# Layer norm over channels behind a depthwise convolution: sums on four column tiles, with values shifted by the mean of half of the channels

### Which function is being tuned?

```python
u = h @ w_pw1 + b_pw1
a, gate = jnp.split(u, 2, axis=-1)
u = a * jax.nn.sigmoid(gate)
z = conv_depthwise_causal(u, w_dw, width=31) + b_dw
mu = jnp.mean(z, axis=-1, keepdims=True)
var = jnp.mean(jnp.square(z - mu), axis=-1, keepdims=True)
z = (z - mu) * lax.rsqrt(var + 1e-6) * ln_g + ln_b
z = jax.nn.silu(z)
return z @ w_pw2 + b_pw2
```

### Which lines change?

The first four tiles of `z` are summed over channels in the middle of the second round, on four column tiles of TensorE, a channel tile on each; a second matmul with ones joins the four. ScalarE turns the result into `shift`, minus the mean of these 512 channels. VectorE adds it to tiles 0 to 3, between its held taps, and TensorE adds it into the accumulators of tiles 4 to 7 through the identity. ScalarE squares tiles 0 to 3 in the round, and TensorE begins the sums of `z` and of the squares before it adds the last held taps. Behind the convolution, ScalarE squares tiles 4 and 5 and VectorE 6 and 7; TensorE finishes both sums, and the variance is the mean of the squares less the square of the mean. Centring is no longer ahead of the squares: tiles 0 and 1 are centred ahead of the variance, tile 2 during the root, and 3 to 7 behind the reciprocal, in the loop that scales the tiles. GpSimd's additions are gone.

```diff
--- GpSimd
-                        if n == pw1_tiles + NWT:
-                            pool.wait_ge(z_ready, 2)
-                            nc.gpsimd.tensor_tensor(z_sum, z[:, 0, :], z[:, 1, :], ALU.add).then_inc(z_summed, 1)
-                            for c in (2, 3):
...
--- ScalarE
-            for first, n in ((0, 4), (4, 2)):
-                act.wait_ge(conv_mm, first // 4 + 1)
-                for c in range(first, first + n):
-                    nc.scalar.activation(z[:, c, :], ps[:, c, :], ACT.Identity,
-                                         bias=par[:, B_DW + c:B_DW + c + 1]).then_inc(z_ready, 1)
-            for c in range(KT):
-                act.wait_ge(centred, c + 1)
+            act.wait_ge(conv_mm, 1)
+            for c in range(4):
+                nc.scalar.activation(z[:, c, :], ps[:, c, :], ACT.Identity,
+                                     bias=par[:, B_DW + c:B_DW + c + 1]).then_inc(z_ready, 1)
+            act.wait_ge(half_mm, 1)
+            nc.scalar.copy(sums, ps[:, 0, :]).then_inc(half_ready, 1)
+            act.wait_ge(shift_mm, 1)
+            nc.scalar.activation(shift, ps[:, 1, :], ACT.Copy, scale=-2.0 / (BLK * D)).then_inc(shift_ready, 1)
+            for c in range(4):
+                act.wait_ge(shifted, c + 1)
                 nc.scalar.activation(z_squares[:, c, :], z[:, c, :], ACT.Square).then_inc(squared, 1)
-            act.wait_ge(var_mm, 1)
-            nc.scalar.activation(ln_root, ps[:, 3, :], ACT.Sqrt, bias=eps, scale=1.0 / D).then_inc(lnroot_ready, 1)
+            act.wait_ge(conv_mm, 2)
+            for c in (4, 5):
+                nc.scalar.activation(z[:, c, :], ps[:, c, :], ACT.Identity,
+                                     bias=par[:, B_DW + c:B_DW + c + 1]).then_inc(z_ready, 1)
+            for c in (4, 5):
+                act.wait_ge(z_ready, c + 1)
+                nc.scalar.activation(z_squares[:, c, :], z[:, c, :], ACT.Square).then_inc(squared, 1)
+            act.wait_ge(sums_mm, 2)
+            nc.scalar.copy(square_sums, ps[:, 2, :]).then_inc(squares_ready, 1)
+            act.wait_ge(mean_mm, 1)
+            nc.scalar.activation(ln_root, ps[:, 4, :], ACT.Square, scale=1.0 / (BLK * D)).then_inc(mean_square, 1)
+            act.wait_ge(var_ready, 1)
+            nc.scalar.activation(ln_root, ln_scale, ACT.Sqrt, bias=eps).then_inc(lnroot_ready, 1)
--- TensorE
+            def sum_channels(bank, tiles, first, begin, end):
+                for g in range(4):
+                    last = nc.tensor.matmul(ps[32 * g:32 * g + 32, bank, :], ones[:, 0:BLK], tiles[:, first + g, :],
+                                            start=begin, stop=end, tile_position=(0, 32 * g))
+                return last
...
                 for n in range(WIDTH - HELD[m]):
+                    if m == 1 and n == 5:
+                        pe.wait_ge(z_ready, 4)
+                        sum_channels(0, z, 0, True, True).then_inc(half_mm, 1)
+                    if m == 1 and n == 8:
+                        pe.wait_ge(half_ready, 1)
+                        nc.tensor.matmul(ps[:, 1, :], ones, sums, start=True, stop=True).then_inc(shift_mm, 1)
...
+                if m == 1:
+                    pe.wait_ge(shift_ready, 1)
+                    for c in range(4):
+                        for r in range(4):
+                            rows, cols = square(r, r)
+                            nc.tensor.matmul(ps[square(r, c)[1], 4 * m + r, :], const[rows, C_EYE:C_EYE + BLK],
+                                             shift[rows, :], start=False, stop=False, tile_position=(32 * r, 32 * c))
+                    pe.wait_ge(squared, 4)
+                    sum_channels(0, z, 0, True, False)
+                    sum_channels(2, z_squares, 0, True, False)
                 pe.wait_ge(held_ready, 4 * m + 4)
...
-            parts = ((z_sum, z_summed, 3), (z[:, 4, :], z_ready, 5), (z[:, 6, :], zv_ready, 1),
-                     (z[:, 5, :], z_ready, 6), (z[:, 7, :], zv_ready, 2))
-            for n, (part, ready, count) in enumerate(parts):
-                pe.wait_ge(ready, count)
-                last = nc.tensor.matmul(ps[:, 2, :], ones, part, start=(n == 0), stop=(n == len(parts) - 1))
-            last.then_inc(mean_mm, 1)
-            for c in range(KT):
-                pe.wait_ge(squared, c + 1)
-                last = nc.tensor.matmul(ps[:, 3, :], ones, z_squares[:, c, :], start=(c == 0), stop=(c == KT - 1))
-            last.then_inc(var_mm, 1)
+            pe.wait_ge(z_ready, 6)
+            pe.wait_ge(zv_ready, 2)
+            sum_channels(0, z, 4, False, True).then_inc(sums_mm, 1)
+            pe.wait_ge(squared, 6)
+            pe.wait_ge(squared_v, 2)
+            sum_channels(2, z_squares, 4, False, True).then_inc(sums_mm, 1)
+            pe.wait_ge(sums_ready, 1)
+            nc.tensor.matmul(ps[:, 4, :], ones, sums, start=True, stop=True).then_inc(mean_mm, 1)
+            pe.wait_ge(squares_ready, 1)
+            nc.tensor.matmul(ps[:, 5, :], ones, square_sums, start=True, stop=True).then_inc(var_mm, 1)
             pe.wait_ge(u_ready, KT)
-            stay_awake(4, 5)
+            stay_awake(6, 5)
--- VectorE
                     for k in range(HELD[m]):
+                        if m == 1 and pair == 1 and k == 8:
+                            dve.wait_ge(shift_ready, 1)
+                            for c in range(4):
+                                V.tensor_tensor(z[:, c, :], z[:, c, :], shift, ALU.add).then_inc(shifted, 1)
...
-            dve.wait_ge(mean_mm, 1)
-            for c in range(KT):
-                V.scalar_tensor_tensor(out=z[:, c, :], in0=ps[:, 2, :], scalar=-1.0 / D, in1=z[:, c, :],
+            for c in (6, 7):
+                dve.wait_ge(zv_ready, c - 5)
+                V.tensor_tensor(z_squares[:, c, :], z[:, c, :], z[:, c, :], ALU.mult).then_inc(squared_v, 1)
+            dve.wait_ge(sums_mm, 1)
+            V.tensor_copy(sums, ps[:, 0, :]).then_inc(sums_ready, 1)
+            def centre(c):
+                V.scalar_tensor_tensor(out=z[:, c, :], in0=ps[:, 4, :], scalar=-1.0 / (BLK * D), in1=z[:, c, :],
                                        op0=ALU.mult, op1=ALU.add).then_inc(centred, 1)
+            def scale_z(c):
+                dve.wait_ge(centred, c + 1)
+                V.tensor_tensor(z[:, c, :], z[:, c, :], ln_scale, ALU.mult).then_inc(zn_ready, 1)
+            dve.wait_ge(mean_square, 1)
+            centre(0)
+            centre(1)
+            dve.wait_ge(var_mm, 1)
+            V.scalar_tensor_tensor(out=ln_scale, in0=ps[:, 5, :], scalar=1.0 / (BLK * D), in1=ln_root,
+                                   op0=ALU.mult, op1=ALU.subtract).then_inc(var_ready, 1)
+            centre(2)
             dve.wait_ge(lnroot_ready, 1)
             link.done(V.reciprocal(ln_scale, ln_root))
-            def scale_z(k):
-                V.tensor_tensor(z[:, k, :], z[:, k, :], ln_scale, ALU.mult).then_inc(zn_ready, 1)
             scale_z(0)
             scale_z(1)
             for k in range(KT):
+                if k + 3 < KT:
+                    centre(k + 3)
                 dve.wait_ge(hThi_ready, 2 * KT + k + 1)
```

More of the change, by code:

```diff
@@ L190, in program @@
         ln_root, ln_scale = sig[:, 0, :], sig[:, 1, :]
-        z_sum = area_c[:, 5120:5632]
+        sums, square_sums = area_c[:, 5120:5632], area_c[:, 5632:6144]
+        shift = sig[:, 1, :]
         held = [z[:, 4:8, :], ring[:, 2, 0:2048].rearrange("p (c s) -> p c s", c=4)]
@@ L252, in program @@
         act_head, dve_head, dve_norm = sem("act_head"), sem("dve_head"), sem("dve_norm")
-        diag_ready, held_ready, conv_mm, zv_ready, z_summed = (
-            sem(n) for n in ("diag_ready", "held_ready", "conv_mm", "zv_ready", "z_summed"))
-        sig_ready, u_ready, z_ready, mean_mm, centred, squared, var_mm, lnroot_ready, zn_ready, \
+        diag_ready, held_ready, conv_mm, zv_ready, half_mm, half_ready, shift_mm, shift_ready, shifted, squared_v, sums_mm, sums_ready, squares_ready, mean_square = (
+            sem(n) for n in ("diag_ready", "held_ready", "conv_mm", "zv_ready", "half_mm", "half_ready", "shift_mm", "shift_ready", "shifted", "squared_v", "sums_mm", "sums_ready", "squares_ready", "mean_square"))
+        sig_ready, u_ready, z_ready, mean_mm, centred, squared, var_ready, var_mm, lnroot_ready, zn_ready, \
             zh_ready, pw2_mm, x2_added, pad_zero, dve_conv = (
-                sem(n) for n in ("sig_ready", "u_ready", "z_ready", "mean_mm", "centred", "squared", "var_mm",
+                sem(n) for n in ("sig_ready", "u_ready", "z_ready", "mean_mm", "centred", "squared", "var_ready", "var_mm",
                                  "lnroot_ready", "zn_ready", "zh_ready", "pw2_mm", "x2_added", "pad_zero",
@@ L454, in _ @@
                     for n in range(pw1_tiles + 2 * TILES):
-                        if n == pw1_tiles + NWT:
-                            pool.wait_ge(z_ready, 2)
```

(5 more changed lines are left out.)

### Where does the old version spend its time?

One profiled execution on the slowest core, in us unless ns is written; L12 is line 12 of the kernel. 1 busy time (PEld: TensorE's weight loads), 2 busy tenths in 40 slices (PEclk: granted clock), 3 DMA queues, 4 the chain that ended last, 5 costly groups with the idle time before them and its releaser, 6 DMA issues. The chain is left out here.

```text
span 1678.1 us, 38818 instructions
## 1 busy us (share of the span) xinstructions
PE 1441.4 (86%) x16208; PEld 937.4 (56%) x16209; DVE 493.3 (29%) x1197; ACT 458.6 (27%) x802; POOL 355.8 (21%) x291
## 2 busy tenths in 40 slices
PE   7999999999988889877688599989998887789882
PEld 6868678686645455434344388556554543455451
DVE  4222112221342122111021589943421221112124
ACT  4242422424312222221122332154122221122222
POOL 3434244342101011000001255511010100011100
PEclk9999999999999999989898799999999998999996
DMA  9212122121579999999999521036399999999995
GB/s 364 101 51 100 51 101 101 51 100 50 241 326 429 428 429 426 429 429 428 428 428 427 206 101 51 10 141 254 120 427 428 428 428 428 429 428 429 428 428 214
DMA packets 39319, 473.81 MB, mean 282 GB/s; under 512 B 6396, under 2 KB 6604, under 8 KB 10848
## 3 DMA queue, kind: packets, MB, share of 16 engines
q1 hardware_dynamic: 34512, 464.42, 66.3%
q0 software_dynamic: 4608, 8.41, 1.3%
q10 hardware_dynamic: 144, 0.17, 0.0%
HBM read 462.48 MB, written 14.68 MB: 284 GB/s over the span
## 5 line engine op out<-in xcount | busy, mean ns | idle before, releaser
L797 PE MATMUL ps<-ring,hgT 128*32 128x256 f32 x4160 | 259.9, 401 | 88.6 <-DMA ring<-w_gu 65.9
L433 POOL TENSOR_TENSOR w_lo<-ring,w_hi 128x512 fp32r<-128x512 f32 x176 | 236.4, 1346 | 368.5 <-ACT w_hi L509 365.6
L448 POOL DMA_INDIRECT y_dram<-area_c,idx_s x96 | 94.4, 984 | 762.8 <-ACT area_c L546 736.0
L797 PEld LDWEIGHTS ps<-ring,hgT 128*32 128x32 f32 x4160 | 144.1, 114 | 196.0 <-DMA ring<-w_gu 78.3
L509 ACT CAST w_hi<-ring 128x512 fp32r<-128x512 f32 x176 | 108.8, 623 | 346.5 <-PE ps L698 346.3
L1132 DVE TENSOR_TENSOR a_e<-sg_e,ps 128x128 f32<-128x128 f32 x94 | 27.1, 288 | 586.0 <-ACT sg_e L541 586.0
L738 PE MATMUL ps<-area_a,block_rows 128*32 128x256 f32 x3136 | 196.5, 392 | 2.3 <-DVE block_rows L1010 2.3
L738 PEld LDWEIGHTS ps<-area_a,block_rows 128*32 128x32 f32 x3136 | 111.7, 115 | 73.4 <-issue 17.2
L810 PE MATMUL ps<-ring,aT_e 128*32 128x256 f32 x2080 | 125.7, 382 | 16.3 <-DMA ring<-w_down 7.4
L541 ACT ACT_TABLE_LOAD x94 | 120.6, 1283 | 32.3 <-DVE wts L1126 30.7
L696 PE MATMUL ps<-w_hi,hT_hi 128*128 128x512 f32 x320 | 125.0, 391 | 2.9 <-DVE hT_lo L1311 2.9
(11 more groups left out here) (205 smaller groups left out, 1748.4 us busy)
## 6 DMA issues: line engine op xcount, KB each, us to landing
ring<-w_gu SPq DMA_DIRECT2D x88, 2048.0 KB, 31.4
ring<-w_down SPq DMA_DIRECT2D x44, 2048.0 KB, 34.4
area_c<-w_gu SPq DMA_DIRECT2D x20, 2048.0 KB, 30.9
area_b<-w_gu SPq DMA_DIRECT2D x20, 2048.0 KB, 34.4
hT<-w_down SPq DMA_DIRECT2D x20, 2048.0 KB, 35.1
ring<-w_pw SPq DMA_DIRECT2D x6, 2048.0 KB, 11.6
ring<-w_qk SPq DMA_DIRECT2D x4, 2048.0 KB, 8.9
ring<-w_v SPq DMA_DIRECT2D x4, 2048.0 KB, 7.9
```

The source lines that it names most:

```text
L433: nc.gpsimd.tensor_tensor(w_lo[:, place, :], ring[:, s, at:at + 512], w_hi[:, place, :].bitcast(F32), ALU.subtract).then_inc(lo_ready, 1)
L448: pool.indirect_dma_start(y_dram[l], bass.IndirectOffsetOnAxis(ap=idx_s[:, b:b + 1].bitcast(U32), axis=0), y_out[:, b, :], None, bounds_ch ...
L797: last = nc.tensor.matmul(ps[32 * g:32 * g + 32, 2, 0:256], hgT[:, n * (KT // 2) + k, :], gate_up[n][:, k, :, g * P:(g + 1) * P], start=(n ...
```

### What were the times without the change?

| | |
|---|---|
| time, median of 3 runs | 1678.91 us (1678.75 to 1679.73) |
| profiled execution | 1679.98 us, span 1678.1 us |
| PE busy | 1441.4 us (86%) |
| DVE busy | 493.3 us (29%) |
| ACT busy | 458.6 us (27%) |
| POOL busy | 355.8 us (21%) |
| DMA | 473.81 MB, mean 282 GB/s |

### What happened to the run time?

The kernel needs nearly the same time, 0.26% less.

The changed kernel takes 1675.08 us (median of 20 runs, 1673.44 to 1680.27) against 1679.19 us (median of 20 runs beside it): a ratio of 0.9974, with a 95% interval from 0.9967 to 0.9981. That is 4.4 us faster. The profiled execution has a span of 1673.5 us against 1678.1.

A forecast was written before the change was run, and what follows sets the result against it. VectorE's held taps were taken to end the convolution, followed by one chain to the second product. 6.9 us won up to the reciprocal, less 2 to 2.6 given back, made about 4.3 net: 1674.8 us, range 1671.8 to 1678.6.

The forecast's parts named there:

- the shorter chain: Between the convolution and the second pointwise product: the reciprocal ends near 1102.0 instead of 1108.93, 6.9 us won.
- TensorE's filled wait: At the convolution's end: TensorE's additions, some 4.5 us, just fit its wait; last held matmuls run faster than 2.02 us.
- The failed step: At the convolution's end: VectorE's held taps, with four shifts of 0.69 us, end it at 1090.3, 1.8 to 2 us later.
- The give-back: In the second pointwise product: VectorE's third operation a tile delays the fifth weight tile; TensorE waits 2 to 2.6 us.
- the expert stage keeps the gain: Behind the product: router and expert loads start about 4.3 us earlier, and the transfer-filled expert stage keeps that.
- The forecast's way to a slower kernel: TensorE at low clock in short waits, passes doubled, column tiles not overlapping: 1682 us; chance of slower 0.06.

### Why the total was right and two of its terms were not

The prediction was 1674.8 us with a range of 1671.8 to 1678.6; the kernel takes 1675.08, and the forecast gain of 4.3 us compares with 4.4 measured. The main term, the shorter chain, was right by its mechanism. That the total came so near is luck: up to the reciprocal 6.9 us were forecast and 5.9 won (8.86 less 3.0), and behind it 2.6 us were forecast as given back and 1.54 were. The two misses of about 1 us each cancelled; by the profiles of other kernels with the same work they are some 6.3 and 2.0 us, and cancel as well.

- **Main cause: a shorter chain between the convolution and the second pointwise product.** The squares no longer wait for the centring, half of both sums is done in the second round, and the rest runs on four column tiles. From the first bias copy behind the convolution to the product's first matmul the kernel before took 23.52 us and the changed one 14.66. The forecast was 14.8 (convolution done at 1090.3, product 3.1 us behind a reciprocal that ends at 1102.0). This term held. (The operations that the prediction lists for it add up to 12.3 us from the convolution's end to the reciprocal's, while it reckons with 11.7; measured are 11.6 from the first bias copy.) A small part of the old chain was not read from its row: the first pass of the mean was released by GpSimd's last addition, which ended at 1090.20, 0.3 us behind the last bias copy.
- **What the column tiles are worth.** With all sums full-width again and the rest of the change kept, the kernel took 1683.11 us, 1.0022 times the kernel before. The chain behind the convolution was 2.0 us longer than in the changed kernel, so the new order alone shortens it by 6.9 us; the convolution was 6.2 longer: the sums taken early cost TensorE 3.70 us for four tiles instead of 1.07.
- **TensorE's filled wait.** The forecast that the last held matmuls, which wait for VectorE's taps, would be faster held: 1.16 us instead of 2.02. Before, TensorE idled 2.19 us ahead of them and ran at a granted clock of 0.50 until 1093 us; the changed kernel has 1.00 there. The first ten passes of the mean, 5.99 us before, took 4.45 wherever ten such passes ran at full clock (the idle matmuls of both kernels). Clock alone is thus an estimated 2.4 us of what was won up to the reciprocal (0.86 and 1.54). The prediction has the first of the two and not the second, and the product's start gives 1.6 us or more back to the low clock, as told below.
- **The failed step: that VectorE's held taps (those that it computes for TensorE to add), with the four shifts among them, still end the convolution, 1.8 to 2 us later.** TensorE's additions end it. VectorE's last tap is done at 1088.28, TensorE starts the last held matmuls at 1089.78 with no wait. With VectorE's four shifts taken out alone the kernel took 1675.25 us, and the convolution (first bias copy of the first round to first of the second) took 24.96 us, as in three kernels with them. The additions were sized at 4.5 us. From the round's first tap to the last held matmuls TensorE needs 24.94 us in the changed kernel's profile and 24.49 in four others with the same matmuls, where its taps alone took 18.3 before (1065.23 to 1084.12, less 0.59 by which the last record reaches over the next): 6.2 to 6.6 us. The distances between starts account for 5.9: 1.00 for the half sum, 1.06 for joining it, 2.00 for the shift and 1.86 for the two early sums. At the changes of tile shape the weight loads stand still for 0.76 to 0.84 us. The Trainium skill, "TensorEngine Tiling (Array Packing)", Key Properties, states that changing the tiling mode drains TensorE; the trace agrees, with these gaps of 0.84 us on both sides of the column-tile groups. The convolution's end moved 3.0 us in the changed kernel's profile and 2.5 in the four others. With the whole shift left out, half sum included, the kernel took 1672.16 us, 3.4 us less, and its convolution was 0.9 us shorter than before the change, with VectorE ending it again.
- **The give-back was mis-sized and has two causes.** Forecast were 2 to 2.6 us in which TensorE waits for the fifth weight tile, since VectorE's loop has three operations a channel tile, so that ScalarE's last high part comes 14.7 us behind the reciprocal and the fifth weight tile late. From the product's first matmul to the first residual addition the changed kernel takes 21.67 us where 20.13 were needed before, 1.54 more, and 22.09 to 22.15, 2.0 more, in three other profiles with the same idling ahead of the product. VectorE needs 1.8 us a tile and not three times 0.69, as its operations of 0.68 us start 0.60 us apart there; the last high part ends 13.6 us behind the reciprocal. And no wait shows, since TensorE, after 4.6 us of idling, runs eight of the product's first matmuls 0.43 us apart instead of 0.23, losing 1.6 us, and reaches the fifth tile just when it is ready. With ten idle matmuls instead of five the low clock was gone and a wait of 1.32 us for the tile stood in its place (21.65 us to the residual); with the centring of tiles 3 to 7 left out the low clock stayed (22.12); with both, 20.09, as before the change.
- **That the expert stage keeps the gain** held: its first product starts 4.7 us earlier and the span is 4.6 us shorter.
- **The forecast's way to a slower kernel (1682 us)**, a low clock in the many short waits and column tiles that do not overlap, did not come about: the granted clock is 1.00 from 1084 us to the product and low only at its start, and eight passes on four column tiles take 1.07 us.

### What carries over to other kernels?

Sums that stand between two big stages are best cut into what can be done while the first stage waits anyway and what must follow it, and packed on column tiles so that the early part fits that wait. Here the early sums of four channel tiles fitted it, and the shift on top of them did not and cost 3.4 us. Count each change of tile shape as a cost of its own. When two engines meet at the end of a stage, price the additions to both: the one that was idle before can become the one that ends it. Where removing one cost changes nothing, look for a second one that covers it, and remove both before calling either free.

### What did the runs show of the hardware?

- Four channel tiles of 128 by 512 in float32 took 3.70 us as full-width matmuls with ones and 1.07 us on four column tiles, 3.5 times less. The Trainium skill, "TensorE: Matmul & The Clock Gate", Measured speedup vs the span model, gives 2.38 times for three column tiles of 512 columns; the trace agrees in kind, with 3.5 times for four.
- With VectorE fed without a gap, two-input operations of 0.68 us in the loop behind the reciprocal start 0.60 us apart (1106.14, 1106.74, 1107.34), so a loop's pace is less than the sum of its rows. The held taps, each of which waits for the tap two before it, start 0.67 us apart (ten in 6.70 us).
- How long the low clock lasts in the product's start varied between executions with the same idle time ahead of it (4.6 us): it held for eight matmuls and a distance to the residual of 21.67 us in one profile, and for ten and 22.09 to 22.15 in three others. What decides it is left open.
